# A hybrid decoder layer on eight cores: turning tiles by transfer instead of on TensorE, rotary by a shuffle, logits without a turn, score groups issued in twos

## What was changed

- The turns of `hb` into `hT` (step `tr`) and of the mixer's output into `oTt` (was `bt`) are DMA transposes on SyncE's queue, instead of TensorE transposes into PSUM and a copy by ACT. `oTt` has three buffers instead of two.
- Rotary: the columns of q and k weights are reordered so that the partner of each row lies within 32 partitions. DVE shuffles the projection's bank into `sh`, POOL multiplies it by the signed sine and adds. The cast by ACT, the permutation product on TensorE (step `pb`) and its PSUM bank are gone.
- Logits: `h2Tf` is now the stationary operand and the 20 router columns are the moving one, so the result has tokens on partitions and its turn (`lgt`) is gone.
- The square of the norms is written to `h2f` instead of `hb`, and ACT's cast of `h2f` to `hb` (now step `h2c`) comes at the end of a slot.
- `merge` issues two score groups in a row and then the two V products of the pair before, each followed by background steps.

```diff
-                    out_.append(dict(k="pa", seq=seq, blk=blk, col=col, j=j))
-                    out_.append(dict(k="pb", seq=seq, j=j, dst=nm))
+                    out_.append(dict(k="pa", seq=seq, blk=blk, col=col, j=j, dst=nm))
...
-            for i, (s_, pv) in enumerate(items):
-                tgt = ((i + 1) * m) // n
-                half = bi + (tgt - bi + 1) // 2
-                out_.append(s_)
-                out_ += bg[bi:half]
-                for l_ in later:
-                    l_[0] -= 1
-                while later and later[0][0] < 0:
-                    out_.append(later.pop(0)[1])
-                pend.append(pv)
-                if len(pend) > 2:
-                    pop_pv(out_)
-                out_ += bg[half:tgt]
-                bi = tgt
+            for i in range(0, n, 2):
+                two = items[i:i + 2]
+                tgt = ((i + len(two)) * m) // n
+                out_ += [s_ for s_, pv in two]
+                for j_, (s_, pv) in enumerate(two):
+                    if len(pend) >= 2 - j_:
+                        pop_pv(out_)
+                    half = bi + (tgt - bi) // 2 if j_ == 0 and len(two) == 2 else tgt
+                    out_ += bg[bi:half]
+                    bi = half
+                    for l_ in later:
+                        l_[0] -= 1
+                    while later and later[0][0] < 0:
+                        out_.append(later.pop(0)[1])
+                pend.extend(pv for s_, pv in two)
...
-            for i in range(NT + 6):
-                add("lgt", i - 6)
+            for i in range(NT + 5):
                 add("logit", i - 5)
                 add("d2", i - 3)
-                add("bt", i - 1)
                 add("otld", i)
                 add("h2tr", i - 4, half=0)
                 add("outp", i - 2, half=0)
                 add("h2tr", i - 4, half=1)
                 add("outp", i - 2, half=1)
                 add("d1", i - 2)
+                add("h2c", i - 3)
...
+        SWAP = list(range(16, 32)) + list(range(16))
...
-                elif k == "tr":
-                    pbv = bank(x["bank"]).bitcast(BF16)
-                    waits(e, x["free"])
-                    e.wait_ge(SEM["dve_consts"], 1)
-                    e.wait_ge(SEM["pool_hb"], x["gi"] + 1)
-                    for kk in range(8):
-                        i_ = e.transpose(out=pbv[:, kk * 128:(kk + 1) * 128], in_=hb[x["hs"]][:, kk * 128:(kk + 1) * 128], identity=ident_b[:])
-                    i_.then_inc(SEM["bg_full"], 1)
...
-                    e.wait_ge(SEM["act_hT"], x["seq"] * NT + t + 1)
+                    gi = x["seq"] * NT + t
+                    e.wait_ge(SEM[f"l_hT{gi % 4}"], 16 * (gi // 4 + 1))
...
-                elif k == "pb":
-                    waits(e, x["free"])
-                    e.wait_ge(SEM["dve_consts"], 4)
-                    e.wait_ge(SEM["act_qr"], x["r"] + 1)
-                    e.matmul(bank(x["bank"]), lhsT=rt_b[:], rhs=qraw_s[x["r"] % 2][:], start=True, stop=True).then_inc(SEM["bg_full"], 1)
...
-                elif k == "bt":
-                    pbv = bank(x["bank"]).bitcast(BF16)
-                    waits(e, x["free"])
-                    e.wait_ge(SEM["l_ot"], 16 * (x["gt"] + 1))
-                    for kk in range(8):
-                        i_ = e.transpose(out=pbv[:, kk * 128:(kk + 1) * 128], in_=ot[:, kk * 128:(kk + 1) * 128], identity=ident_b[:])
-                    i_.then_inc(SEM["bg_full"], 1)
...
-                        i_ = e.matmul(bank(x["bank"])[0:20, 0:128], lhsT=wr_f[:, kk, :], rhs=h2Tf[:, kk, :], start=(kk == 0), stop=(kk == 7))
+                        i_ = e.matmul(bank(x["bank"])[:, 0:20], lhsT=h2Tf[:, kk, :], rhs=wr_f[:, kk, :], start=(kk == 0), stop=(kk == 7))
                     i_.then_inc(SEM["bg_full"], 1)
-                elif k == "lgt":
-                    waits(e, x["free"])
-                    e.wait_ge(SEM["dve_lgT"], x["gt"] + 1)
-                    e.transpose(out=bank(x["bank"])[:, 0:20], in_=lgT[0:20, :], identity=ident_f[0:20, 0:20]).then_inc(SEM["bg_full"], 1)
...
-                    e.activation(out=hb[x["hs"]][:], in_=xs[x["n"] % 3][:], func=AF.Square, scale=1.0 / 32, accum_out=ap).then_inc(SEM["act_self"], 1)
+                    e.activation(out=h2f[x["hs"]][:], in_=xs[x["n"] % 3][:], func=AF.Square, scale=1.0 / 32, accum_out=ap).then_inc(SEM["act_self"], 1)
...
-                elif k == "tr":
-                    t = x["t"]
-                    e.wait_ge(SEM["bg_full"], x["full"])
-                    e.copy(out=hT[:, :, t * 128:(t + 1) * 128], in_=bank(x["bank"]).bitcast(BF16).rearrange("p (k c) -> p k c", k=8)).then_inc(SEM["act_hT"], 1)
...
-                elif k == "pa":
-                    e.wait_ge(SEM["bg_full"], x["full"])
-                    waits(e, x["qw"])
-                    e.copy(out=qraw_s[x["r"] % 2][:], in_=bank(x["bank"])).then_inc(SEM["act_qr"], 1)
...
-                elif k == "d2":
+                elif k == "h2c":
+                    waits(e, x["hbw"])
                     e.wait_ge(SEM["pool_h2"], x["gt"] + 1)
                     e.copy(out=hb[x["hs"]][:], in_=h2f[x["hs"]][:]).then_inc(SEM["act_h2c"], 1)
...
                 elif k == "pa":
                     r, j = x["r"], x["j"]
-                    e.wait_ge(SEM["act_qr"], r + 1)
+                    e.wait_ge(SEM["bg_full"], x["full"])
                     e.wait_ge(SEM["l_rope"], 32)
                     if r >= 2:
                         e.wait_ge(SEM["pool_rope"], r - 1)
+                    e.stream_shuffle(out=sh_s[r % 2][:], in_=bank(x["bank"]), mask=SWAP).then_inc(SEM["dve_sh"], 1)
                     e.tensor_tensor(out=rt1_s[r % 2][:], in0=bank(x["bank"]), in1=cosb[:, j * 512:(j + 1) * 512], op=ALU.mult).then_inc(SEM["dve_rt1"], 1)
-                elif k == "pb":
-                    r, j = x["r"], x["j"]
-                    e.wait_ge(SEM["bg_full"], x["full"])
-                    if r >= 1:
-                        e.wait_ge(SEM["pool_rope"], r)
-                    e.tensor_tensor(out=rt2[:], in0=bank(x["bank"]), in1=sinb[:, j * 512:(j + 1) * 512], op=ALU.mult).then_inc(SEM["dve_rt2"], 1)
...
                 elif k == "logit":
-                    e.wait_ge(SEM["bg_full"], x["full"])
-                    waits(e, x["ow"])
-                    e.tensor_copy(out=lgT[0:20, :], in_=bank(x["bank"])[0:20, 0:128]).then_inc(SEM["dve_lgT"], 1)
-                elif k == "lgt":
...
+                    waits(e, x["hbw"])
                     e.tensor_tensor(out=hb[hs][:], in0=h2f[hs][:], in1=B1[:], op=ALU.add).then_inc(SEM["pool_hb"], 1)
-                elif k == "pb":
+                elif k == "pa":
                     r, cs = x["r"], slice(x["j"] * 512, (x["j"] + 1) * 512)
-                    e.wait_ge(SEM["dve_rt2"], r + 1)
+                    e.wait_ge(SEM["l_rope"], 32)
+                    e.wait_ge(SEM["dve_sh"], r + 1)
+                    if r >= 1:
+                        e.wait_ge(SEM["pool_rope"], r)
+                    e.tensor_tensor(out=rt2[:], in0=sh_s[r % 2][:], in1=sinb[:, cs], op=ALU.mult).then_inc(SEM["pool_rt2"], 1)
+                    e.wait_ge(SEM["pool_rt2"], r + 1)
+                    e.wait_ge(SEM["dve_rt1"], r + 1)
                     waits(e, x["dw"])
                     e.tensor_tensor(out=DST[x["dst"]][:, cs], in0=rt1_s[r % 2][:], in1=rt2[:], op=ALU.add).then_inc(SEM["pool_rope"], 1)
...
+                elif k == "tr":
+                    gi, t = x["gi"], x["t"]
+                    waits(e, x["tw"])
+                    e.wait_ge(SEM["pool_hb"], gi + 1)
+                    e.dma_start_transpose(out=hT[:, :, t * 128:(t + 1) * 128], in_=hb[x["hs"]][:]).then_inc(SEM[f"l_hT{gi % 4}"], 16)
...
-                    e.dma_start(out=ot[:], in_=od[gt * 128:(gt + 1) * 128, :]).then_inc(SEM["l_ot"], 16)
+                    e.dma_start_transpose(out=oTt[gt % 3][:], in_=od[gt * 128:(gt + 1) * 128, :]).then_inc(SEM[f"l_oT{gt % 3}"], 16)
...
+    perm = _rotary_order()
+    sign = np.where(perm < 32, -1.0, 1.0).astype(np.float32)[:, None]
+    cosT = np.concatenate([cos[perm]] * 2, axis=0).astype(ml_dtypes.bfloat16)
+    sinT = np.concatenate([sin[perm] * sign] * 2, axis=0).astype(ml_dtypes.bfloat16)
+    return ident, tri, swam, np.ascontiguousarray(cosT), np.ascontiguousarray(sinT)
+
+
+def _rotary_order():
+    return np.concatenate([np.arange(16), np.arange(32, 48), np.arange(16, 32), np.arange(48, 64)])
...
-    w_in0 = f(w_in)[0]
+    w_in0 = f(w_in)[0].copy()
+    for c0, c1 in ((0, 1024), (1536, 2176)):
+        w_in0[:, c0:c1] = w_in0[:, c0:c1].reshape(D, -1, 64)[:, :, _rotary_order()].reshape(D, c1 - c0)
```

More of the change, by code:

```diff
@@ L162, in build_nc @@
         wub = [rA.alloc(f"wub{i}", [128, 8, 256], BF16) for i in range(2)]
-        qraw_s = [rA.alloc(f"qraw{i}", [128, 512], BF16) for i in range(2)]
+        sh_s = [rA.alloc(f"sh{i}", [128, 512], F32) for i in range(2)]
         rt1_s = [rA.alloc(f"rt1_{i}", [128, 512], F32) for i in range(2)]
```

(42 more changed lines are left out.)

63 lines of the change are left out of this document (22 added, 41 removed).

## The program it belongs to

```python
def reference(x, c, ...):          # x: (32, 2048, 1024), c: (32, 1024)
    c_act = jax.nn.silu(c)
    mod = c_act @ w_ada[l] + b_ada[l]
    sh1, sc1, gt1, sh2, sc2, gt2 = [m[:, None, :] for m in jnp.split(mod, 6, axis=-1)]
    h = rmsnorm(x, g_mix[l]) * (1.0 + sc1) + sh1
    proj = h @ w_in[l]             # (B, S, 2304)
    dq, dk, dv, sq, sk, sv = jnp.split(proj, SPLIT_POINTS, axis=-1)
    # causal differential attention: 4 heads, two 64-wide q/k halves, one 128-wide v
    dq, dk = apply_rope(dq, cos, sin), apply_rope(dk, cos, sin)
    o_diff = diff_attention(dq, dk, dv, lam)    # (softmax(q0 k0) - lam * softmax(q1 k1)) v
    o_diff = rmsnorm(o_diff, g_diff_sub[l]) * (1.0 - lambda_init)
    # sliding window of 128 with sinks: 8 query heads, 2 key heads of 64
    sq, sk = apply_rope(sq, cos, sin), apply_rope(sk, cos, sin)
    o_swa = swa_attention(sq, sk, sv, swa_sinks[l])
    mix = jnp.concatenate([o_diff, o_swa], axis=-1) @ w_out[l]
    x = x + gt1 * mix
    h2 = rmsnorm(x, g_ffn[l]) * (1.0 + sc2) + sh2
    y = hierarchical_moe(h2, ...)  # top-1 of 4 groups, top-2 of its 4 experts, SwiGLU, width 512
    x = x + gt2 * y
    return rmsnorm(x, g_final)

def apply_rope(x, cos, sin):
    x1, x2 = jnp.split(x, 2, axis=-1)
    return x * cos + jnp.concatenate([-x2, x1], axis=-1) * sin
```

## The kernel as it stood

| | |
|---|---|
| time, median of 3 executions (lowest, highest) | 4593.8 us (4507.13, 4600.07) |
| the profiled execution's own time | 4554.32 us |
| its span, slowest core (core 1) | 4552.8 us |
| spans of the 8 cores | 4342.7 to 4552.8 us |
| PE, DVE, ACT, POOL busy over the span | 3104.5, 1875.3, 1884.8, 1412.3 us |
| PE busy from 250 to 2900 us | 1771.3 us of 2650 (67%) |
| DVE and ACT busy from 250 to 2900 us | 1258.7 us (47%), 1176.7 us (44%) |
| granted TensorE clock in stretches of that part | 0.62 to 0.88 |
| granted TensorE clock from 3100 us on | 0.90 |

### Profiler output for the unedited kernel

One profiled execution on the slowest core, in us unless ns is written; L12 is line 12 of the kernel. 1 busy time (PEld: TensorE's weight loads), 2 busy tenths in 40 slices (PEclk: granted clock), 3 DMA queues, 4 the chain that ended last, 5 costly groups with the idle time before them and its releaser, 6 DMA issues.

```text
span 4552.8 us, 75723 instructions; the slowest of 8 cores (4342.7 to 4552.8 us)
## 1 busy us (share of the span) xinstructions
PE 3104.5 (68%) x23023; PEld 1687.9 (37%) x23023; DVE 1875.3 (41%) x3973; ACT 1884.8 (41%) x2978; POOL 1412.3 (31%) x1105
## 2 busy tenths in 40 slices
PE   3668865677755576773567775373778876887887
PEld 0235443444433244442344443142333333333443
DVE  0225654354445344554444444433333332333443
ACT  0226563344436344444344443231344443443544
POOL 0222313122223222213312221122445453554554
PEclk7789987788968788986778896587899998998998
DMA  9433552523423344442321110442684799789661
GB/s 169 154 99 58 87 117 97 117 66 86 95 58 107 119 101 90 84 86 84 101 83 65 51 53 22 163 159 61 196 261 139 253 292 312 240 274 319 185 198 54
DMA packets 264427, 609.26 MB, mean 134 GB/s; under 512 B 93920, under 2 KB 143840, under 8 KB 250224
## 3 DMA queue, kind: packets, MB, share of 16 engines
q0 software_dynamic: 141072, 363.55, 31.1%
q1 hardware_dynamic: 122976, 240.87, 16.4%
HBM read 933.51 MB, written 170.33 MB: 242 GB/s over the span
## 4 chain that ended last, share of the span: by engine, by line
PE 38%; issue 13%; DMA 13%; DVE 11%; ACT 9%; POOL 6%; another core or an unknown queue 6%; SPq 1%; DVEq 1%; ACTq 0%; POOLq 0%
PE ps L1373 8%; PE ps L695 7%; PE ps L770 4%; PE ps L727 3%; DMA W_x<-wsc_d,B_wix 3%; PE ps L1381 3%; PE ps L786 3%; DMA W_x<-wsc_gu,B_wix 3%; POOL A_h2f L1211 3%; ACT A_pT L861 3%; PE ps L711 2%; PE ps L686 2%; PE ps L668 2%; ACT A_qraw L844 2%
## 5 line engine op out<-in xcount | busy, mean ns | idle before, releaser
L861 ACT ACTIVATE A_pT<-ps 128x1024 bf16<-128x1024 f32 (+3 forms) x768 | 695.9, 914 | 599.5 <-PE ps L711 447.2
L695 PE MATMUL ps<-A_hT,A_wub 128*128 128x512 bf16 x1664 | 442.6, 414 | 138.9 <-DVE A_rt L1079 81.2
L1373 PE MATMUL ps<-W_x,B_hgT 128*128 128x512 bf16 x1392 | 377.5, 433 | 166.9 <-ACT B_hgT L1457 87.8
L727 PE MATMUL ps<-A_dv,A_pT 128*128 128x129 bf16 x4352 | 395.9, 235 | 76.3 <-issue 32.6
L1556 DVE SCALAR_TENSOR_TENSOR B_am<-ps,B_cwab,B_sg 128x512 bf16<-128x512 f32 x174 | 130.6, 751 | 596.8 <-PE ps L1373 246.1
L727 PEld LDWEIGHTS ps<-A_dv,A_pT 128*128 128x128 bf16 x4352 | 305.0, 105 | 174.3 <-issue 115.7
L1211 POOL TENSOR_TENSOR A_h2f<-A_h2f,P_B 128x1024 f32<-128x1024 f32 x64 | 151.5, 2367 | 573.6 <-DVE A_h2f L1150 573.6
L1079 DVE TENSOR_TENSOR A_rt<-ps,A_cosb 128x512 f32<-128x512 f32 x208 | 143.8, 691 | 448.8 <-ACT A_qraw L844 443.3
L1373 PE MATMUL ps<-W_y,B_hgT 128*128 128x512 bf16 x1392 | 318.2, 382 | 1.4 <-issue 1.4
L1184 POOL TENSOR_TENSOR A_hb<-A_h2f,P_B 128x1024 bf16<-128x1024 f32 x64 | 154.2, 2409 | 507.9 <-DVE A_h2f L1064 507.9
L711 PE MATMUL ps<-A_qT,A_kT 64*128 64x128 bf16 x4352 | 253.5, 233 | 77.9 <-ACT A_pT L861 44.6
(11 more groups left out here) (197 smaller groups left out, 5554.1 us busy)
## 6 DMA issues: line engine op xcount, KB each, us to landing
A_xs<-x SPq DMA_DIRECT2D x128, 512.0 KB, 4.4
xhd<-A_xs SPq DMA_DIRECT2D x64, 512.0 KB, 3.1
Ada_adst<-w_ada SPq DMA_DIRECT2D x8, 2048.0 KB, 10.2
A_wub<-wsc_in SPq DMA_DIRECT2D x32, 512.0 KB, 4.0
wsc_gu<-w_gate POOLq DMA_DIRECT2D x16, 1024.0 KB, 22.5
wsc_gu<-w_up POOLq DMA_DIRECT2D x16, 1024.0 KB, 24.0
wsc_d<-w_down POOLq DMA_DIRECT2D x16, 1024.0 KB, 25.6
A_xs<-w_out SPq DMA_DIRECT2D x32, 512.0 KB, 4.4
```

The lines of the kernel that those rows point to most:

```text
L695: i_ = e.matmul(pb, lhsT=w[:, kk, col * 128:(col + 1) * 128], rhs=hT[:, kk, j * 512:(j + 1) * 512], start=(kk == 0), stop=(kk == 7))
L727: i_ = e.matmul(bank(ob)[:, m * 129:(m + 1) * 129], lhsT=pt[:, o0:o0 + 128], rhs=dv[:, x["c0"] + ci, h, :], start=(x["c0"] == 0 and ci == ...
L861: e.activation(out=dst, in_=src, func=AF.Exp, scale=0.125).then_inc(SEM["act_pr"], 1)
L1373: i_ = e.matmul(bank(bk), lhsT=hgT[n % 2][:, k, :], rhs=wset[n % 2][ex][:, part + k * 512:part + (k + 1) * 512], start=(k == 0), stop=(k = ...
```

## Measured

Change in run time: -7.8%.

The kernel after took 4197.69 us (median of 10 executions, 4160.54 to 4267.16), the kernel before 4583.9 us in the same sets: ratio 0.922, 95% interval 0.914 to 0.931. It is faster by 7.8%. The forecast was 4220 us in a range of 4060 to 4420.

The account below looks back on a forecast made before the run. The prediction took the mixer to be bound by TensorE's work and rotary waits, with no engine full. Its terms, 173 + 80 + 150 + 40 - 65 = 378 us off 4594, gave 4216, predicted as 4220 us, range 4060 to 4420.

Parts of the forecast that it names:

- The place: Mixer, 250 to 2900 us: the part that changes, with no engine full; the expert stage, some 1450 us, stays as it is.
- The TensorE work taken away: Mixer, TensorE: rotary product 84.3 us, turns of hb and ot 45.1 and 43.6 us, 173 us in all, counted as gain.
- the logit term: Logit product: half of its 144.8 us off with 20 columns instead of 128, plus its small turn; 80 us together.
- The rotary's waits: Mixer: the rotary product's waits on DVE and ACT, 225 us, lose their cause; about a third return, so 150 us gained.
- the 234 us that the forecast gave it: Rotary in the mixer: 84.3 us of TensorE product removed, together with 150 us of waits staying gone.
- Groups in twos: Mixer: score groups in twos halve changes between 64-row and 128-row products; 40 us of gain allowed, priced by no row.
- The turning transfers: 128 tiles turned by transfers, guessed 4 to 6 us each; v products wait longer for POOL's longer chain; 65 us charged.
- The danger named: Turning transfers over 12 us hold SyncE's queue and both hb buffers, giving 4700 us; slower had chance 0.06.
- The sum: Whole kernel: 173 + 80 + 150 + 40 - 65 = 378 us of gain, from 4594 to 4216 us.

## Review

### Why the sum came out right, and which of its steps did not

The forecast of 4220 us met 4198 us, but not by its terms. The main cause of the outcome is two changes: the shuffled rotary, which takes ACT's casts of q and k and a product behind them out of the chain, and ACT's cast of `h2f`, moved later in its queue, where it no longer stops ACT until POOL's sum is there. With only these two changed (and the squares of the norms written elsewhere), the four cores of the die that repeats best took 4007 us (median span), against 4378 before and 4000 with the whole change: 371 of 378 us. On the slowest core the two gained 340 us (4224 against 4564 of the same set), the whole change 386 (4198 against 4584). Alone they bring 230 us (rotary) and 209 us (late cast); they overlap by 68 us. That the two nearly equal the whole is in part chance: the other parts bring 71 and cost 64 us.

For the cast, one instruction was moved (with the store that follows it) and nothing else, so its effect is shown; a part of it is that the granted clock in the mixer was 0.85 in that trace against 0.82. For the rotary, more work on TensorE was ruled out, but ACT's casts, the second PSUM bank and the product's place in the order were not parted.

How a stop in ACT's queue reaches TensorE can be seen in the kernel before. This is its timeline on core 4 around one cast (start us, duration, engine, line; behind it the idle time and its releaser):

```profile
940.62 2.34 POOL L1211 TENSOR_TENSOR A_h2f<-A_h2f,P_B 128x1024 f32<-128x1024 f32 x1
940.77 2.34 DVE L1111 SCALAR_TENSOR_TENSOR A_evj<-A_ev 128x128 bf16<-128x128 f32 x1
...
943.05 1.04 ACT L887 CAST A_hb<-A_h2f 128x1024 bf16<-128x1024 f32 x1 [4.07 <-POOL A_h2f L1211]
944.00 1.00 ACT L873 COPY A_oTt<-ps 128x1024 bf16<-128x1024 bf16 x1
...
944.91 1.03 ACT L861 ACTIVATE A_pT<-ps 128x1024 bf16<-128x1024 f32 x1
...
945.82 0.59 ACT L844 CAST A_qraw<-ps 128x512 bf16<-128x512 f32 x1
...
946.55 0.59 PE L701 MATMUL ps<-A_qraw,P_rt_b 128*128 128x512 bf16 x1 [4.90 <-ACT A_qraw L844]
946.65 0.69 DVE L1079 TENSOR_TENSOR A_rt<-ps,A_cosb 128x512 f32<-128x512 f32 x1 [3.53 <-ACT A_qraw L844]
```

ACT stands 4.07 us until POOL's sum is there. Only then come, in the queue's order, the cast, the copy of the turned tile, an exponential, and the rotary's cast of a projected tile, whose input had long been there: the projection that it reads started at 938.96 us and took 1.90 us. TensorE and DVE stand 4.90 and 3.53 us behind that last cast. The trace puts such waits down to that cast or to DVE's product behind it, since those came last; the stop that made them late is two engines away. The Trainium skill, page "Perfetto Trace Analysis", section "Tensor Engine Instruction (MATMUL, LD_WEIGHTS)", calls the queues of ACT, DVE and GpSimd strictly first in, first out; the trace agrees, as everything behind the 4.07 us of idle time came after it.

Step by step:

- **The place.** The forecast had the mixer as the part that changes and the experts as they are. Right: on core 4 the mixer and its tail got 370 us shorter, the experts moved by 4 us.
- **The TensorE work taken away, 173 us of rotary product and turns, and 80 us of logits, counted in full.** This step failed for the 173 us; for the logits no run tells. Busy time of TensorE in the mixer did fall by 180 us, but it was not what the time hung on. With one product more in each projection, 208 in all, as many as the rotary product had been (84.3 us before), that die took 3999 us against 4000. With both turns back on TensorE and ACT's two copies back, 90 us of work and 223 us of waits ahead of it, it took 3984 and 4021 us in two executions; some of that work may have been paid by a higher granted clock (0.85 against 0.82 in the mixer). A TensorE that is busy 67% of a stage and waits the rest of it, for others in a fixed order, can take up such work.
- **The size of the logit term.** The product fell from 144.8 to 130.2 us, not by half: with 20 moving columns it still took 273 ns (303 before), and its load of 128 float columns grew from 110 to 203 ns.
- **The rotary's waits, 225 us, of which 150 us were to stay gone.** The direction was right and the part is the largest; with the rotary put back into the kernel after, that die lost 178 us, and alone it brought 230, near the 234 us that the forecast gave it as work and waits together. But the account rested on a misread row: the 157.0 us that the rotary product waited for DVE were in good part the early cast's. With only the cast moved and the rotary as before, that wait was 50.3 us where a core of the kernel before had 156.5. Waits did come back, as forecast: those for the rotary's steps on ACT and DVE went from 342 to 190 us on core 4, with the late cast's help.
- **The late cast, which had no term.** The list of changes names it, and the forecast has no word on it. It is worth 209 us alone, and 62 us in the company of the rest: put early again in the kernel after, it gave 4062 us instead of 4000. Beside the shuffled rotary, with the rest as before, it is worth 141 us (4148 to 4007). The trace of the kernel before told of it: ACT idle 201.8 us from 340 to 2500 us for POOL's sum, an idle time of an engine that is 44% busy.
- **Groups in twos, 40 us of gain.** The sign was wrong. Issued singly the kernel took 4149.5 us against 4197.7, and 3936 against 4000 on that die: the twos cost 64 us. They save 35 us of TensorE's busy time in the 64-row score products, but the wait of the score products on exponentials is 136.3 us in twos and 69.0 us singly. With two score buffers a pair can only start when both exponentials before it are done; that this is the cause of the 64 us was not tested. The Trainium skill, page "TensorEngine Tiling (Array Packing)", section "Key Properties", says that a change of tiling mode drains TensorE; the 35 us of busy time that the twos save agree with its sign, though no run shows that draining is what they save.
- **The turning transfers, 65 us of cost with POOL's longer chain.** They land in 3.8 us (hb) and 4.5 us (ot), about as guessed, but the waits ahead of the v products went down, from 123.0 to 33.7 us on core 4, where the forecast had them grow. A part of the 65 us was spent at the start: the first score product starts at 344.3 us with the transfers and at 313.2 us with the turns back on TensorE. On balance the turns put back changed nothing. The danger named, transfers of over 12 us that hold the queue, did not come as a rule: one landed after 25.3 us, but the plain transfers of the same tile before had one of 23.8 us.
- **The sum.** Its 378 us are, by part, 234 for the rotary, 89 for the turns, 80 for the logits, less 65 for transfers and POOL (104 us for these three together), 40 for the twos, and nothing for the cast. Measured on that die, the parts put on one after the other, they are 230 us for the rotary, 141 for the late cast, 71 for transfers and logits together, and a loss of 64 for the twos, again 378. So the rotary's total was near, the others were not, and 141 us without a term stood in for 33 us too much on transfers and logits and 104 us on the twos. That the sum met the time is luck.

Transfers and new logits together are worth 71 us where groups are issued singly (4007 us without them, 3936 with them). The transfers taken back alone, in the kernel with twos, cost nothing on balance; so the 71 us may be the logits', or hidden there by the twos. No run parts these.

### What to carry to other kernels

In a kernel in which all engines walk one list of steps in order, look for the instruction of a half-idle engine that waits for another engine while ready work of the critical chain stands behind it in the same queue; moving it to a place where its input is there can be worth as much as removing work, here 209 us for one cast, and 62 us once the other changes were in. A wait row names the engine that came last, so follow that engine's own waits one step further before the row's microseconds are credited to the part that is changed. And price TensorE work only after asking whether it would be missed: one product more in each projection is a cheap test, and here it answered that 84 us cost nothing in the kernel after. Look at the granted clock as well when two traces are compared: here it moved by up to 0.03 in the mixer between kernels, and with it the time of the same products.

### What the runs showed of the hardware

DVE operations with two SBUF inputs stretched beside POOL's here. In the timeline above, DVE's square of 128x128 took 2.34 us, as long as POOL's sum next to it, where its undisturbed ones take 0.29 us. With the whole change the causal mask on DVE went from a mean of 313 ns to 546 ns on core 4, at an unchanged median; with only the rotary changed, and so the sine product on POOL, it was 418 ns, and with only the cast moved 371 ns (core 0):

```profile
L1090 DVE TENSOR_TENSOR A_pT<-A_pT,P_tri_b x256: 279/291/1356, 329.2 to 2794.8; 128x256 bf16<-128x256 bf16 x128
```

```profile
L1033 DVE TENSOR_TENSOR A_pT<-A_pT,P_tri_b x256: 275/293/1677, 345.1 to 2491.7; 128x256 bf16<-128x256 bf16 x128
```

(min/median/max in ns, before and then after.) DVE's products that read PSUM and one SBUF tile kept their times (691 and 673 ns for the cosine product). The Trainium skill, page "SBUF — State Buffer", section "SBUF: two separate sides", says that DVE and GpSimd arbitrate for a pair of ports held exclusively for a whole instruction when a DVE operation has two SBUF inputs; the trace agrees, with 2.34 us beside 2.34 us.

A turning transfer of 256 KB from DRAM took 4.5 us to land, the plain one of the same tile before it 3.1 us, and SyncE was held 1.3 us by each (0.38 us for the plain one; medians, core 1):

```profile
L1315 SPq DMA_DIRECT2D A_ot<-od x64: 319/383/1237, 796.5 to 3094.4; - x64
```

```profile
L1265 SPq DMA_TRANSPOSE A_oTt<-od x64: 1222/1319/19296, 812.5 to 2738.9; - x64
```

The Trainium skill, page "Advanced Engine Details and Errata", section "X-Bar Transpose (TRN2)", has transposing transfers as fast as plain ones; here one of 256 KB is 1.4 us slower to land. TensorE waited 42.4 us in two waits for these transfers on core 1, against 64.1 us in 14 for the plain ones before, so the difference did not show as a longer wait.
